# The input blocks join the order of steps, and attention is merged by TensorE's columns

**Profile.** How to read it: one execution, slowest core, us unless ns; L and a number is a source line. 1 busy time by engine, 2 the same in 40 slices (tenths; PEclk the granted TensorE clock), 3 DMA queues, 4 the chain that set the end, 5 groups by cost and what they waited for, 6 DMA issues and landing times.

```text
span 3865.5 us, 81357 instructions; the slowest of 8 cores (3842.2 to 3865.5 us)
## 1 busy us (share of the span) xinstructions
PE 3454.8 (89%) x22320; PEld 1868.3 (48%) x22320; DVE 2641.8 (68%) x3697; ACT 1810.6 (47%) x3899; POOL 1536.1 (40%) x1824
## 2 busy tenths in 40 slices
PE   5999998888777999988999999989886889999798
PEld 3555554444334454444655555444443444454455
DVE  3763444777789888986467344558778889889634
ACT  2105344555455665543421433455555475655343
POOL 1221010556566666661112100136666666666110
PEclk7999999999878999999999999999997889999899
DMA  6676663889967788877767566469996868887575
GB/s 129 58 74 105 122 120 96 150 158 163 133 123 124 126 138 136 136 114 74 103 84 74 86 117 121 99 128 167 154 162 123 132 112 132 134 143 115 110 100 98
DMA packets 1055636, 461.46 MB, mean 119 GB/s; under 512 B 833632, under 2 KB 1014240, under 8 KB 1055216
## 3 DMA queue, kind: packets, MB, share of 16 engines
q0 software_dynamic: 333568, 155.21, 34.8%
q1 hardware_dynamic: 689392, 208.76, 30.6%
q10 hardware_dynamic: 32256, 92.29, 7.7%
HBM read 376.40 MB, written 65.60 MB: 114 GB/s over the span
## 4 chain that ended last, share of the span: by engine, by line
PE 67%; DVE 12%; issue 7%; DMA 6%; ACT 4%; POOL 2%; DVEq 0%; ACTq 0%; POOLq 0%; SPq 0%
PE ps L688 20%; PE ps L703 17%; DVE rem L1055 9%; PE ps L654 9%; PE ps L716 7%; PE ps L673 6%; DMA rows_t<-rows_w 4%; PE ps L740 4%; PE ps L759 3%; POOL rows_w L1128 2%; DVE hT L994 2%; PE ps L641 2%; ACT ps L922 1%; DMA xs<-x 1%; DVE hn L985 1%
## 5 line engine op out<-in xcount | busy, mean ns | idle before, releaser
L1128 POOL TENSOR_TENSOR rows_w<-rem 128x452 bf16<-128x452 f32 (+19 forms) x1440 | 1210.4, 842 | 769.4 <-DVE rem L1055 746.3
L994 DVE TENSOR_TENSOR hT<-ps,hT 128x432 f32<-128x432 f32 (+1 forms) x1440 | 816.1, 578 | 601.6 <-PE ps L703 474.6
L1055 DVE TENSOR_TENSOR_SCAN rem<-ps,rem,cbf_s 128x414 f32<-128x414 f32 (+11 forms) x896 | 968.7, 1081 | 191.2 <-ACT ps L922 114.0
L703 PE MATMUL ps<-big,wm 128*128 128x432 bf16 (+1 forms) x5120 | 999.7, 339 | 63.5 <-DVE hT L994 59.3
L688 PE MATMUL ps<-hn,wm 128*128 128x432 bf16 (+1 forms) x5120 | 962.9, 340 | 11.8 <-DVE hn L985 6.5
L922 ACT ACTIVATE ps<-ps 128x452 f32<-128x452 f32 (+19 forms) x1440 | 664.9, 481 | 506.2 <-PE ps L740 497.9
L703 PEld LDWEIGHTS ps<-big,wm 128*128 128x128 bf16 x5120 | 486.5, 98 | 495.5 <-issue 144.0
L688 PEld LDWEIGHTS ps<-hn,wm 128*128 128x128 bf16 x5120 | 498.8, 98 | 415.9 <-issue 38.0
L1055 DVE TENSOR_TENSOR_SCAN rem<-ps,cbf_s 128x475 f32<-128x475 f32 (+16 forms) x544 | 489.8, 900 | 166.1 <-ACT ps L922 119.3
L740 PE MATMUL ps<-kT,qz 128*128 128x452 bf16 (+19 forms) x1440 | 453.9, 345 | 121.2 <-DVE rem L1055 119.0
L857 ACT ACTIVATE rt<-ps 128x432 f32<-128x432 f32 (+1 forms) x640 | 327.7, 512 | 443.9 <-PE ps L688 425.9
(11 more groups left out here) (51 smaller groups left out, 1374.3 us busy)
## 6 DMA issues: line engine op xcount, KB each, us to landing
wm<-mlp_w POOLq DMA_DIRECT2D x192, 512.0 KB, 6.6
keep_m<-wm ACTq DMA_DIRECT2D x64, 512.0 KB, 6.1
wm<-keep_m ACTq DMA_DIRECT2D x64, 512.0 KB, 4.4
wc<-conv_w_in POOLq DMA_DIRECT2D x96, 256.0 KB, 6.6
wq<-attn_w_qkv POOLq DMA_DIRECT2D x48, 256.0 KB, 5.8
keep_q<-wq ACTq DMA_DIRECT2D x48, 256.0 KB, 2.4
wq<-keep_q ACTq DMA_DIRECT2D x48, 256.0 KB, 3.8
wm<-conv_w_out POOLq DMA_DIRECT2D x16, 512.0 KB, 5.7
```

The source lines that it names most:

```text
L703: ins = e.matmul(psum[bi][:, 0:w], lhsT=view[:, k, c0:c0 + 128], rhs=big[:, 4 * (g % 2) + k, t0:t0 + w], start=k == 0, stop=k == MLP_G - 1)
L994: e.tensor_tensor(out=hT[:, cb, t0:t0 + w], in0=psum[BANK[s]][:, 0:w], in1=hT[:, cb, t0:t0 + w], op=ALU.add).then_inc(S["resid"], mark("re ...
L1055: e.tensor_tensor_scan(out=rem[u % NREM][0:nq, 0:n + 1], data0=psum[u % 4][0:nq, 0:n + 1], data1=masked, initial=start, op0=ALU.mult, op1= ...
L1128: e.tensor_tensor(out=wrow[half][i][0:nq, w0:w0 + n], in0=rem[u % NREM][0:nq, 0:n], in1=rem[u % NREM][0:nq, 1:n + 1], op=ALU.subtract).the ...
```

**Timings so far.**

| | before |
|---|---|
| median of 3 | 3864.31 us |
| profiled execution, its own time | 3867.08 us |
| its span on the slowest core | 3865.5 us |
| spans of the 8 cores | 3842.2 to 3865.5 us |
| PE / DVE / ACT / POOL busy | 3454.8 / 2641.8 / 1810.6 / 1536.1 us |
| chain that ended last, by engine | PE 67%, DVE 12%, issue 7%, DMA 6%, ACT 4%, POOL 2% |
| first 70 us, DMA moved | 12.44 MB, at 178 GB/s |
| issue to landing there, median: x block / wm / wq / wc | 9.8 / 17.1 / 27.2 / 43.5 us |
| one group of 48 conv matmuls (two steps of a 432 tile) | 9.62 us |
| PE, last x block (8 transposes) | 1.06 us |
| norm of one tile: 8 squares, ln, exp, 8 products | 8 x 547, 531, 562, 8 x 662 ns |

**Computes.**

```
h = concat(meta[16], x[2048])                     # 2064 x 1024 per sequence, float32
for i in range(4):
    y = rmsnorm(h, g)
    if i % 2 == 0:                                # gated short convolution
        b, c, v = split(y @ w_in[1024, 3072])
        h += (b * causal_conv3(c * v)) @ w_out
    else:                                         # stick-breaking attention, 16 heads of 64
        z = q @ k.T / 8
        log_1m = where(causal, log_sigmoid(-z), 0)
        tail = sum(log_1m) - cumsum(log_1m)
        h += (where(causal, exp(log_sigmoid(z) + tail), 0) @ v) @ w_out
    h += square(relu(rmsnorm(h, g2) @ w1[1024, 4096])) @ w2
out = rmsnorm(h, g_final)[16:]
```

**Patch.** Three parts. (1) The input becomes steps of ORDER ("meta" and "in"), their PSUM banks come from the common ring, and the conv steps of chunks 0 and 1 are done tile by tile as soon as the tile's norm is there; the norms of the later tiles and the later blocks are laid between them. x has four buffers in place of three, in the space of the upper half of `big`. (2) The first loads of wm and wq are issued at the conv steps of chunks 3 and 5, not at the start. (3) Two merges in each attention layer use `merge_even`, which counts TensorE's columns of both lists, scores and projections included, and takes background steps while they are behind the scan cost; one limit goes from 0.88 to 0.9. The steps themselves, MLP's blocks among them, stay as they were.

```diff
-NXS, NOS = 3, 4
+NXS, NOS = 4, 4
+def pe_cost(s):
+    kind = s[0]
+    if kind == "z":
+        return row_units(s[2], s[4])[s[6]][3] + 60
+    if kind == "o":
+        return 190 * len(row_blocks(s[2], s[4]))
+    if kind == "qkv":
+        return TILES[s[5]][1] * 8
+    return bg_cost(s)
+
+def merge_even(fg, bg, last=1.0):
+    scans = sum(map(fg_cost, fg))
+    done, ahead = 0.0, 0.0
+    for s in fg:
+        done += fg_cost(s)
+        if done <= last * scans:
+            ahead += pe_cost(s)
+    rate = (ahead + sum(map(pe_cost, bg))) / (last * scans)
+    out, i, j, scan, pe = [], 0, 0, 0.0, 0.0
+    while i < len(fg) or j < len(bg):
+        if j >= len(bg) or (i < len(fg) and pe >= rate * scan):
+            s = fg[i]
+            scan += fg_cost(s)
+            i += 1
+        else:
+            s = bg[j]
+            j += 1
+        pe += pe_cost(s)
+        out.append(s)
+    return out
...
 def build_order():
-    order = norm_steps((0, "mix"), "A")
-    order += merge(conv_steps(0, "A"), norm_steps((0, "mix"), "B"), bg_cost, bg_cost)
+    def norm0(ti):
+        steps = norm_steps((0, "mix"), half_of(ti))
+        return [s for s in steps if s[2] == ti]
+    def begin(ti):
+        return [("cin", 0, c, ti) for c in range(2)]
+    blocks = [("in", b) for b in range(16)]
+    order = [("meta",)] + blocks[:4]
+    order += merge(norm0(0), blocks[4:7], bg_cost, lambda s: 1)
+    order += merge(begin(0), norm0(1), bg_cost, bg_cost)
+    order += merge(begin(1), blocks[7:10] + norm0(2), bg_cost, lambda s: max(bg_cost(s), 2000))
+    order += merge(begin(2), blocks[10:13] + norm0(3), bg_cost, lambda s: max(bg_cost(s), 2000))
+    order += merge(conv_steps(0, "A")[6:], blocks[13:] + norm0(4), bg_cost, lambda s: max(bg_cost(s), 2000), last=0.6)
     order += conv_steps(0, "B")
     order += out_steps(0, "A")
...
-        order += merge(attn_a, mlp_b[40:] + norm_steps((a, "mix"), "B"), last=0.88)
+        order += merge_even(attn_a, mlp_b[40:] + norm_steps((a, "mix"), "B"), last=0.9)
...
-        order += merge(attn_b[i:], out_steps(a, "A") + norm_steps((a, "mlp"), "A") + mlp_steps(a, "A"), last=1.02)
+        order += merge_even(attn_b[i:], out_steps(a, "A") + norm_steps((a, "mlp"), "A") + mlp_steps(a, "A"), last=1.02)
...
+FIRST_LOADS = {"wc": -1, "wm": INDEX["cin", 0, 3, 0], "wq": INDEX["cin", 0, 5, 0]}
...
-            i = -1 if n < RING[r] else INDEX[LAST_USE[LOADS[r][n - RING[r]]]]
+            i = FIRST_LOADS[r] if n < RING[r] else INDEX[LAST_USE[LOADS[r][n - RING[r]]]]
...
+        with ExitStack() as ph:
+            big_low = sb("big_low", [128, 4 * T], BF16, ph)
+            xs = [sb(f"xs{i}", [128, D], F32, ph) for i in range(NXS)]
...
-            xs = [sb(f"xs{i}", [128, D], F32, ph) for i in range(NXS)]
```

More of the change, by code:

```diff
@@ L331, in free_event @@
     kind = s[0]
+    if kind == "in":
+        return ("in_act", "in_dve")[sec], s[1]
+    if kind == "meta":
+        return "in_meta", 0
     if kind == "ss":
@@ L352, in assign_banks @@
             ring = list(range(8))
-        need = 3 if kind == "cin" else int(kind in ("mm1", "mm2", "out", "qkv", "o", "outp") or (kind == "ss" and s[3] == 0))
+        need = 3 if kind == "cin" else 2 if kind == "in" else int(kind in ("mm1", "mm2", "out", "qkv", "o", "outp", "meta") or (kind == "ss" and s[3] == 0))
         for sec in range(need):
@@ L361, in assign_banks @@
                 last[b] = (s, 2 - sec)
+            elif kind == "in":
+                bank[s, sec] = b
+                last[b] = (s, sec)
             elif kind == "ss":
@@ L609, in bank_free, with pe_meta, pe_input @@
                 e.wait_ge(S[sem], at(sem, ev))
-        def pe_input(e):
+        def pe_meta(e, s):
             e.wait_ge(S["const"], 64)
             e.wait_ge(S["metas"], 16)
+            bi = BANK[s]
             for k in range(KC):
-                ins = e.transpose(psum[0][:, k * NMETA:(k + 1) * NMETA], ms[0:NMETA, k * 128:(k + 1) * 128],
+                ins = e.transpose(psum[bi][:, k * NMETA:(k + 1) * NMETA], ms[0:NMETA, k * 128:(k + 1) * 128],
                                   identf[0:NMETA, 0:NMETA])
             ins.then_inc(S["tmeta"], mark("tmeta", 0))
[L618 to L631, removed]
+            freed[bi] = free_event(s)
+        def pe_input(e, s):
+            b = s[1]
+            i = b % NXS
+            e.wait_ge(S[f"xin{i}"], 16 * (b // NXS + 1))
+            for half in range(2):
+                bi = BANK[s, half]
+                bank_free(e, bi)
+                for q in range(4):
+                    k = half * 4 + q
+                    ins = e.transpose(psum[bi][:, q * 128:(q + 1) * 128], xs[i][:, k * 128:(k + 1) * 128], identf[:, :])
+                ins.then_inc(S["tin"], mark("tin", (b, half)))
+                freed[bi] = free_event(s, half)
         def pe_ss(e, s):
@@ L781, in pe_program @@
         def pe_program(e):
-            pe_input(e)
-            does = {"ss": pe_ss, "cin": pe_conv, "out": pe_out, "mm1": pe_mm1, "mm2": pe_mm2, "qkv": pe_qkv,
+            does = {"meta": pe_meta, "in": pe_input, "ss": pe_ss, "cin": pe_conv, "out": pe_out, "mm1": pe_mm1, "mm2": pe_mm2, "qkv": pe_qkv,
                     "z": pe_scores, "o": pe_values, "outp": pe_output}
@@ L790, in pe_program, with act_input @@
                         freed[u % 4] = ("scan", ZS[s[1]][u])
[L793 to L799, removed]
+        def act_input(e, s):
+            b = s[1]
+            e.wait_ge(S["tin"], at("tin", (b, 0)))
+            col = 128 * (15 - b)
+            e.activation(out=hT[:, 0:4, col:col + 128],
+                         in_=psum[BANK[s, 0]][:, 0:512].rearrange("p (k t) -> p k t", t=128),
+                         func=AF.Copy).then_inc(S["in_act"], mark("in_act", b))
         def act_square(e, s):
@@ L943, in act_program @@
         def act_program(e):
-            act_input(e)
-            does = {"sq": act_square, "rstd": act_rstd, "cin": act_conv, "mm1": act_relu, "qkv": act_qkv, "z": act_keep, "oe": act_values,
+            does = {"in": act_input, "sq": act_square, "rstd": act_rstd, "cin": act_conv, "mm1": act_relu, "qkv": act_qkv, "z": act_keep, "oe": act_values,
                     "outp": act_output}
@@ L954, in act_program, with dve_meta, dve_input @@
                         act_load(e, r, n, w)
-        def dve_input(e):
+        def dve_meta(e, s):
             e.wait_ge(S["tmeta"], at("tmeta", 0))
             e.tensor_copy(out=hT[:, :, SEQ:T],
-                          in_=psum[0][:, 0:KC * NMETA].rearrange("p (k t) -> p k t", t=NMETA)).then_inc(
+                          in_=psum[BANK[s]][:, 0:KC * NMETA].rearrange("p (k t) -> p k t", t=NMETA)).then_inc(
                 S["in_meta"], mark("in_meta", 0))
[L962 to L967, removed]
+        def dve_input(e, s):
+            b = s[1]
+            e.wait_ge(S["tin"], at("tin", (b, 1)))
+            col = 128 * (15 - b)
+            e.tensor_copy(out=hT[:, 4:8, col:col + 128],
+                          in_=psum[BANK[s, 1]][:, 0:512].rearrange("p (k t) -> p k t", t=128)).then_inc(
+                S["in_dve"], mark("in_dve", b))
         def dve_norm(e, s):
@@ L1068, in dve_program @@
         def dve_program(e):
-            dve_input(e)
-            does = {"hn": dve_norm, "cin": dve_conv, "out": dve_resid, "mm2": dve_resid, "one": dve_one, "z": dve_scan,
+            does = {"meta": dve_meta, "in": dve_input, "hn": dve_norm, "cin": dve_conv, "out": dve_resid, "mm2": dve_resid, "one": dve_one, "z": dve_scan,
                     "outp": dve_output}
```

**Estimate beforehand.** The prediction took the start to be bound by loading x and the in-order work after it, and attention by VectorE's scans, 80 to 90% busy; 3864 - 28 (start) - 8 (attention) = 3828 us, 8 times in 10 between 3800 and 3850.

**After the run.** The edit cost 2.3% of the run time.

The changed kernel took 3956.88 us (median of four), the kernel before 3865.05 us: a ratio of 1.023, 95% interval 1.0213 to 1.0247. In one of the four, at 4290.95 us, one die was disturbed; without it the median is 3955.24 us, 90 us slower than before, and all ratios and medians from here on leave such executions out.

What follows compares the result with a forecast made beforehand.

Steps and rivals of the forecast that it cites:

- 28 us gained at the start: Start of the kernel: first conv step 51 us earlier, less time given back between conv steps; net about 28 us gained.
- 8 us gained in attention: Both attention layers: metering the MLP by TensorE's work in the second merge gains 4 us per layer, 8 in all.
- Smoothing gives little, 4 us per layer: Attention: VectorE's scans, unchanged, are 80 to 90% busy throughout, so smoothing gains only 4 us per attention layer.
- The tail is short: End of attention's first half: the tail is short, the limit going only from 0.88 to 0.90; no separate size given.
- Bunches of MLP steps starve the scans: 3876 us: Attention, both layers: MLP bunches ahead of score steps cut VectorE's share 2%, costing 40 us; time 3876 us; slower 0.04.
- The first conv step at 32 us: Start: four blocks in at about 18 us, a norm about 12 more; first conv step near 32 us, 51 earlier.
- Given back: about 11 + 5 + 5 to 10 us: Between conv steps: about 11 us of transposes, 5 us of mean-square matmuls and 5 to 10 us of gaps lost.

**Why the prediction was wrong.**

The prediction summed 28 us gained at the start and 8 us gained in attention to 3828 us, range 3800 to 3850; measured were 3956.88 us, about 90 us over before. The step that failed is the one on attention: not 8 us gained but, on the median core, 78 us lost there. The start failed too: 28 us were expected and nothing was gained.

**The main cause is the order that the new merge makes in attention.** With the merge by TensorE's columns in the first half of attention alone, the kernel took 1.0141 of the time before (interval 1.0111 to 1.017); in the second half alone 1.0057 (1.004 to 1.0074); with the new start alone 0.9969 (0.992 to 1.0018), no difference. In medians these are 55 us, 22 us and -1 us, 76 of the 90; what the other 14 are is open. In the trace of the changed kernel the median core's 79.4 us are 47.8 in the two first halves, 22.5 in the two second halves, 7.5 right behind them, 1.3 at the start.

**"Smoothing gives little, 4 us per layer."** This was the gain put on both attention merges. The prediction took it that evening out TensorE's work can only help a little. But the new merge keeps the sum of TensorE's columns level against the scans, so that MLP steps are withheld around projections and value steps and come in runs later. In the first half, the fourth of a chunk's six row groups, which holds three projections, got seven of the MLP's short second-layer matmul steps where it had two long first-layer ones; TensorE was already full there (8.10 of 8.10 us). With this half metered alone, that group grew from 44.1 to 58.3 us over five chunks and the sixth from 38.9 to 46.2, while the first and the third shrank only from 62.9 to 57.5 and from 61.9 to 56.0 us. That is 8 of the 24 us that the half lost in layer 1; the others are in the first chunk and the last two. The old rule, by share of scan cost, gave each scan its even portion of MLP steps, and each second-layer step also brings VectorE a residual add (578 ns on average in the profile of before). In the Trainium skill, Perfetto Trace Analysis (Optimization Strategy) says that a kernel whose limiting engine changes over time may gain by interleaving its regimes. This mix of scans and MLP already had both engines near full before the change (TensorE 46.82 and VectorE 44.40 us of 50 in a stretch of the second half), so there was little left to gain; what the two would take one after the other no run here shows.

**"The tail is short."** The prediction counted nothing for the later limit of the first merge. The limit went only from 0.88 to 0.90, but that put the last norm of half B behind the first scores of the last chunk, and with the metering in place it cost 7.5 and 13.8 us in the two layers: with the first half metered alone, the ratio fell from 1.0141 at the limit 0.90 to 1.0075 at 0.88.

**The clock was left out of the sum.** The prediction saw clock 0.71 in the tail and counted nothing for it. With the first half metered, TensorE stood at 1.2 GHz (granted clock 0.5) for 68.6 and 63.8 us of chunks 0 to 6 instead of 37.5 and 34.1. At half the clock 30 us more of it are at most 15 of the 24 and 31 us lost: an upper bound, since TensorE also idled in part of them. The same matmuls kept TensorE busy 13 us longer over the whole half (392.8 for 379.6 us in layer 1, 391.0 for 378.0 in layer 3), which fits that; the rest of the loss is TensorE idle, mostly before score matmuls whose PSUM bank a scan has yet to free (59.8 against 46.7 us). The Trainium skill, TensorE: Matmul & The Clock Gate (A second HAM failure mode: psum-queue depth-cycling), tells of a kernel whose short idle spells between matmul groups made the clock swing between its levels. The trace agrees: in chunks 0 to 6 of layer 1's first half the clock stood at the lower level 6 times before and 12 times with that half metered (median core).

**"Bunches of MLP steps starve the scans: 3876 us."** The prediction named this as the strongest way to the other side, priced it at 40 us, which the gains would have left at 11 us over before, and gave slower a chance of 0.04. In kind it was what happened. VectorE's busy share of both layers' attention fell by 2.4 points (84.6% to 82.2%), near the 2% of that rival, but attention took 70 us longer, and no gain stood against it. In the second half a cause within the order is shown: with nothing changed but that the second-layer MLP steps go out two by two, the halves became 11.9 and 11.1 us longer, against 11.2 and 11.3 in the changed kernel, and TensorE's waits for VectorE's residual adds grew from 29.5 to 38.9 us, as they did with that half metered (38.9). But pairs are not all: metered without pairs those waits were back at 29.4 us, yet the second halves were still 8.2 and 4.9 us longer, the scans waited longer for their scores' sigmoids (60.4 against 33.4 us), and 10.9 us of MLP fell behind the last scan. In the first half pairs alone cost 0.7 us, metering with them 17, metering without them 2 to 5, where 3 us are scatter: there it takes both, and which step of that combination does it stays open.

**"The first conv step at 32 us."** It came at 39.6 on the median core (82.7 before): 43 us gained, not 51. On the slowest core the fourth block was transposed by 22.4 us, not 18, and the norm took another 17 us, not 12: the order lays the next blocks between its steps, and TensorE waited 3.22 us for the fifth block's data with the mean-square matmuls behind it. That the conv weights (wc) come sooner without the loads of wm and wq ahead of them held: they landed in a median of 24.2 us in place of 43.5.

**"Given back: about 11 + 5 + 5 to 10 us."** These were transposes, mean-square matmuls and gaps between the conv steps. From first to last conv step it took 217.2 us instead of 172.9, so 44 us were given back, all of the gain. The pieces, from the trace: transposes 8.4 us and mean-square matmuls 5.0 us more (against 11 and 5 predicted), idle 23.1 against 1.2 us, where the gaps had been put at 5 to 10, and 25.0 us at 1.2 GHz against 2.2, worth at most 11 us, for which nothing had been counted; their sum, 46 us, is a little over since idle time at the lower level counts twice. What was missed is the order within the new start: each tile's norm product is laid behind the conv steps of the tile before it, on engines that work through one list, so TensorE finishes those, and then waits for VectorE with nothing to do, twice for 6.9 and 6.5 us, with 7.8 us more of short waits for ScalarE's squares; and after the pauses it runs at the lower clock. In the pause of 6.88 us, 5.8 are the end of that norm: logarithm, exponential and eight products in a row. Before, three norms were done ahead and no conv step waited at all. No run moved the products ahead, so this part is read from the trace alone.

**What to carry to other kernels.**

When two engines are both 80 to 90% busy, an order that evens the load of one can idle both: here even portions per scan were faster than even columns of TensorE. Ask what a background step costs every engine (a metering by both was not run), and look at the largest run between two steps of the critical kind, not at averages. A later merge limit is not a small number if it moves one long step past a boundary. Work started earlier can lose its gain again where the next piece's producer stands behind the consumer's current piece; ask of each early start what its engine does next, and at which clock.

**What the runs showed of the hardware that was not expected.**

In the changed start TensorE's clock fell to its lower level within each idle spell of 6.46 to 6.88 us, and the 24 conv matmuls behind it took 6.04 to 7.34 us in place of 4.54; behind a shorter one of 2.31 us, with short waits after it, 24 took 6.83. An order alone, with the same matmuls, doubled the spells at the lower level in a half of attention. And the intervals of a fixed order repeat closely: the second half of layer 1's attention lay between 575.7 and 577.6 us in all four kernels that left its order alone (the first half between 461.2 and 464.8 in three), so effects of 10 us in a time of 3860 could be placed by interval where the totals scattered by more.
